# Pooling's running sums on another engine, reversed channel groups and two more residual buffers in a two-layer hybrid decoder on eight cores

**Profiler page.** The page is one execution under the profiler, slowest core; times in us unless marked ns, Lnnn a source line. Parts: engine busy times, 40 slices in busy tenths (PEclk is TensorE's granted clock), DMA queues, the critical chain, the costliest instruction groups (busy, mean ns, idle before and its releaser), DMA issues.

```text
span 4111.8 us, 62548 instructions; the slowest of 8 cores (4098.2 to 4111.8 us)
## 1 busy us (share of the span) xinstructions
PE 3960.4 (96%) x24698; PEld 1973.2 (48%) x25194; DVE 2250.9 (55%) x2998; ACT 883.3 (21%) x1554; POOL 91.2 (2%) x174
## 2 busy tenths in 40 slices
PE   7899999999899999999999999999999999999996
PEld 3444444444444444444444444444444444444443
DVE  3999644443466666611169994444436666663007
ACT  3201311112322232211121122111133222321002
POOL 0000000000000000000000000000000000000000
PEclk8999999999999999999999999999999999999998
DMA  9435544547634343355553334333493343424554
GB/s 220 72 54 76 86 64 66 78 72 156 138 69 85 66 85 69 60 131 125 125 129 68 66 63 88 78 64 65 97 209 78 67 87 66 84 60 101 121 128 139
DMA packets 75649, 385.97 MB, mean 94 GB/s; under 512 B 8288, under 2 KB 28000, under 8 KB 58336
## 3 DMA queue, kind: packets, MB, share of 16 engines
q0 software_dynamic: 24480, 272.90, 36.6%
q1 hardware_dynamic: 32864, 70.41, 5.9%
q10 hardware_dynamic: 18016, 38.62, 3.0%
HBM read 607.13 MB, written 47.67 MB: 159 GB/s over the span
## 4 chain that ended last, share of the span: by engine, by line
PE 85%; DVE 7%; issue 4%; DMA 3%; ACT 1%; SPq 0%; DVEq 0%; ACTq 0%
PE PS L263 38%; PE PS L272 37%; PE PS L273 8%; DVE AR L863 4%; DVE AR L866 3%; PE PS L369 1%; DMA AR<-x 1%; DMA x_d<-AR 1%; DMA AR<-x_d 0%; SPq L1322 0%; ACT AR L716 0%; PE PS L301 0%; ACT AR L744 0%; DVEq L854 0%; ACT L716 0%
## 5 line engine op out<-in xcount | busy, mean ns | idle before, releaser
L272 PE MATMUL PS<-AR 128*128 128x512 bf16 x7751 | 2083.4, 381 | 41.3 <-DVE AR L863 41.3
L263 PE MATMUL PS<-AR 128*128 128x512 bf16 x7922 | 1838.4, 381 | 35.0 <-DVE AR L885 23.0
L273 PE MATMUL PS<-AR 128*128 128x81 bf16 (+2 forms) x8080 | 1614.8, 200 | 18.1 <-issue 0.4
L863 DVE TENSOR_TENSOR AR<-PS,AR 128x512 f32<-128x512 f32 (+5 forms) x1384 | 851.8, 634 | 1423.6 <-PE PS L273 886.9
L272 PEld LDWEIGHTS PS<-AR 128*128 128x128 bf16 x8080 | 786.8, 97 | 1016.2 <-issue 64.2
L263 PEld LDWEIGHTS PS<-AR 128*128 128x128 bf16 x8080 | 758.8, 98 | 923.4 <-issue 41.2
L866 DVE SCALAR_TENSOR_TENSOR AR<-AR 128x1137 f32<-128x1137 f32 (+7 forms) x954 | 929.8, 1014 | 322.3 <-ACT AR L791 280.1
L273 PEld LDWEIGHTS PS<-AR 128*128 128x128 bf16 x8080 | 795.9, 98 | 65.4 <-issue 1.9
L863 DVE TENSOR_TENSOR AR<-AR 128x1105 f32<-128x1105 f32 (+13 forms) x553 | 456.8, 849 | 69.9 <-ACT AR L815 14.7
L716 ACT ACTIVATE AR<-AR 128x512 f32<-128x512 f32 (+1 forms) x256 | 169.2, 664 | 955.6 <-DVE AR L863 954.8
L782 ACT ACTIVATE AR<-AR 128x1137 f32<-128x1137 f32 x176 | 218.9, 1244 | 633.9 <-DVE AR L863 633.8
(11 more groups left out here) (96 smaller groups left out, 473.7 us busy)
## 6 DMA issues: line engine op xcount, KB each, us to landing
AR<-wb POOLq DMA_DIRECT2D x99, 2048.0 KB, 15.3
x_d<-AR ACTq DMA_DIRECT2D x48, 552.5 KB, 11.4
AR<-x_d SPq DMA_DIRECT2D x48, 552.5 KB, 5.4
AR<-wd POOLq DMA_DIRECT2D x16, 1408.0 KB, 11.1
AR<-wd POOLq DMA_DIRECT2D x16, 1152.0 KB, 9.7
AR<-wr POOLq DMA_DIRECT2D x32, 512.0 KB, 6.1
AR<-x SPq DMA_DIRECT2D x16, 552.5 KB, 13.8
AR<-x SPq DMA_DIRECT2D x8, 640.0 KB, 16.4
```

The lines of the kernel that those rows point to most:

```text
L263: i = e.matmul(ps[:, 0:512], lhs(k), rhs(k, o, o + 512), start=k == 0, stop=k == nk - 1)
L272: i = e.matmul(ps[:, 0:512], lhs(k), rhs(k, o + 512, o + 1024), start=k == 0, stop=k == nk - 1)
L273: i = e.matmul(ps[:, 512:593 - o], lhs(k), rhs(k, o + 1024, T), start=k == 0, stop=k == nk - 1)
L863: return D.done(e.tensor_tensor(out=out, in0=in0, in1=in1, op=op), *name)
```

**Starting point.**

| | before |
|---|---|
| median of 3 runs | 4115.02 us (4113.92 to 4451.71) |
| the profiled execution's own time | 4113.35 us |
| span of its slowest core, all cores | 4111.8 us (4098.2 to 4111.8) |
| TensorE (matmul) busy | 3960.4 us, 96% |
| VectorE busy | 2250.9 us, 55% |
| ScalarE busy | 883.3 us, 21% |
| GpSimd busy | 91.2 us, 2% |
| mean granted TensorE clock | 0.987 to 0.989 |

**Computes.**

```python
# per layer (DEPTH = 2, D_MODEL = 2048, branches 512 wide)
xn = rmsnorm(x, norm_mix[l])
a_in, a_gate, g_u, g_v, c_b, c_c, c_h, p_in, gate_logits = split(xn @ w_in[l])
a, st = causal_dwconv(a_in * sigmoid(a_gate), past_conf[l], conf_dw[l])      # 31 taps, mixer A
br_a = silu(layernorm(a, ...)) @ w_branch[l, 0]
u = gelu(g_u)
v = layernorm(gelu(g_v), ...)
br_b = chunk_spatial_gate(u, v, gmlp_ws[l], gmlp_b[l]) @ w_branch[l, 1]      # mixer B
z, st = causal_dwconv(c_c * c_h, past_sconv[l], sconv_dw[l])                 # 3 taps, mixer C
br_c = (c_b * z) @ w_branch[l, 2]
pm, st = multiscale_pool(p_in, past_pool[l], start_pos)                      # mixer D
pm = einsum('btgc,gce->btge', pm.reshape(B, T, 4, 128), pool_w[l]).reshape(B, T, 512) * pool_scale[l]
br_d = pm @ w_branch[l, 3]
g = sigmoid(gate_logits).reshape(B, T, 4, D_MODEL)
merged = g[:, :, 0] * br_a + g[:, :, 1] * br_b + g[:, :, 2] * br_c + g[:, :, 3] * br_d
x = x + merged @ w_o[l]                                                      # the residual
h, st = causal_dwconv(rmsnorm(x, norm_ffn[l]) @ ffn_up[l], past_ffn[l], ffn_dw[l])
x = x + (silu(h_g) * h_v) @ ffn_down[l]

# multiscale_pool: channel group g of 128 channels takes the mean of the last
# 2, 4, 8 or 16 positions (g = 0, 1, 2, 3) and subtracts the input itself
```

**Change tried.** Mixer D's additions move from VectorE to GpSimd (`windows`), which does each as an instruction of its own between its weight loads; VectorE keeps the last scaling and subtraction (`pool_in`) and does it for group c - 1 during product "ch" of group c, and for the last group at the start of the gates. The channel groups of mixers C and D are taken in the order 3, 2, 1, 0, so that the group with four additions is first and the one with a single addition last. The product "gu" 3 comes ahead of the first spatial products "vm" 0, and "pl" stands one product later. The taps of mixer A are dealt out anew (104 instead of 98 before the gates in layer 0). The branch weights are issued one gate weight later. The reload of x has six buffers (XR) instead of four: the two at STO and all four accumulators.

```diff
+CORD = (3, 2, 1, 0)
...
-    XR = [fv(STO, T), fv(STO + T, T), ACC[0], ACC[1]]
+    XR = [fv(STO, T), fv(STO + T, T)] + ACC
...
-    REST = [("gu", 0), ("gu", 1), ("gu", 2), ("vm", 0), ("gu", 3), ("vm", 1), ("cc", 0), ("vm", 2), ("ch", 0),
-            ("vm", 3), ("cb", 0), ("pp", 0), ("cc", 1), ("ch", 1), ("pl", 0), ("cb", 1), ("pp", 1), ("cc", 2),
-            ("ch", 2), ("pl", 1), ("cb", 2), ("pp", 2), ("cc", 3), ("ch", 3), ("pl", 2), ("cb", 3), ("pp", 3)]
+    REST = [("gu", 0), ("gu", 1), ("gu", 2), ("gu", 3), ("vm", 0), ("vm", 1), ("cc", 0), ("vm", 2), ("ch", 0),
+            ("vm", 3), ("cb", 0), ("pp", 0), ("cc", 1), ("ch", 1), ("cb", 1), ("pl", 0), ("pp", 1), ("cc", 2),
+            ("ch", 2), ("cb", 2), ("pl", 1), ("pp", 2), ("cc", 3), ("ch", 3), ("cb", 3), ("pl", 2), ("pp", 3)]
     TAPS = {("ai", 0): 3, ("ag", 1): 4, ("ai", 1): 3, ("ag", 2): 4, ("ai", 2): 3, ("ag", 3): 4, ("ai", 3): 3,
-            ("gu", 2): 4, ("gu", 3): 3, ("cc", 0): 3, ("ch", 0): 1, ("cb", 0): 4, ("pp", 0): 2,
-            ("cc", 1): 3, ("ch", 1): 2, ("cb", 1): 5, ("pp", 1): 1, ("cc", 2): 3, ("ch", 2): 2, ("cb", 2): 5,
-            ("cc", 3): 3, ("ch", 3): 2, ("cb", 3): 5}
+            ("gu", 2): 4, ("gu", 3): 3, ("cc", 0): 3, ("ch", 0): 1, ("cb", 0): 4, ("pp", 0): 4,
+            ("cc", 1): 3, ("ch", 1): 1, ("cb", 1): 4, ("pp", 1): 4, ("cc", 2): 3, ("ch", 2): 1, ("cb", 2): 4,
+            ("pp", 2): 4, ("cc", 3): 3, ("ch", 3): 1, ("cb", 3): 4, ("pp", 3): 3}
...
+            def pool_in(c):                       # VectorE
+                d = CORD[c]
+                src = PT[d % 2]
+                e.wait_ge(s.pool_done, at["win", l, c])
+                if c >= 2:
+                    e.wait_ge(s.pe_done, at["p", "pl", l, c - 2])
...
+                stt(pb[:, 0:TP], src[:, 15:15 + TP], win, PBUF[:, 15:15 + TP], MUL, SUB)
...
                 elif kind == "ch":
...
+                    if c:
+                        pool_in(c - 1)
                     taps(TAPS[kind, c])
...
-                    src = PBUF                    # VectorE, in "pp" of group c
-                    for i in range(c + 1):
-                        sh = 1 << i
-                        lo = 2 * sh - 1
-                        tt(PT[i % 2][:, lo:1360], src[:, lo:1360], src[:, lo - sh:1360 - sh], ADD)
-                        src = PT[i % 2]
-                        own()
...
+            pool_in(3)
             e.wait_ge(s.act_done, at["odp", l, 3])
...
-                            taps((5, 5, 3, 5, 5, 2, 6, 124, 0, 0, 0, 0)[n])
+                            taps((4, 4, 2, 4, 4, 2, 4, 124, 0, 0, 0, 0)[n])
...
+        def windows(l, c):                        # GpSimd
+            e.wait_ge(s.dve_done, at["pb", l, c])
+            e.wait_ge(s.act_done, at["hdc", l, c])
+            src = PBUF
+            for i in range(CORD[c] + 1):
+                sh = 1 << i
+                lo = 2 * sh - 1
+                e.wait_ge(s.pool_done, G.n)
+                G.done(e.tensor_tensor(out=PT[i % 2][:, lo:1360], in0=src[:, lo:1360],
+                                       in1=src[:, lo - sh:1360 - sh], op=ALU.add), "win", l, c)
+                src = PT[i % 2]
...
+            if w == ("CD", l, 3):
+                windows(l, 0)
             if kind == "G":
...
+                if i < 3:
+                    windows(l, i + 1)
+                if i:
+                    branch_weights(l, i - 1)
...
             def x_again(m):
-                if m >= 4:
-                    e.wait_ge(s.xs_landed[m % 4], at["xs", l, m - 4])
-                    e.wait_ge(s.act_done, at["sq", "f%d" % l, "p", m - 4])
+                if m >= 6:
+                    e.wait_ge(s.xs_landed[m % 6], at["xs", l, m - 6])
+                    e.wait_ge(s.act_done, at["sq", "f%d" % l, "p", m - 6])
...
             e.wait_ge(s.dve_done, at["mg", l, "p", 15])
-            x_again(2)
-            x_again(3)
+            for m in range(2, 6):
+                x_again(m)
```

More of the change, by code:

```diff
@@ L375, in pool @@
                 e.wait_ge(s.dve_done, at["pm", l, c])
-                first(("pl", l, c), 0, 1, lambda k: POOLW[:, 4 * l + c, :], lambda k, a, b: PMB[c % 2][:, a:b])
-                rest(("pl", l, c), 0, 1, lambda k: POOLW[:, 4 * l + c, :], lambda k, a, b: PMB[c % 2][:, a:b])
+                pw = POOLW[:, 4 * l + CORD[c], :]
+                first(("pl", l, c), 0, 1, lambda k: pw, lambda k, a, b: PMB[c % 2][:, a:b])
+                rest(("pl", l, c), 0, 1, lambda k: pw, lambda k, a, b: PMB[c % 2][:, a:b])
             def spatial(h):
@@ L524, in scalar_program @@
         OVL = Landed(s.ov_landed, at)
-        XS = [Landed(s.xs_landed[i], at) for i in range(4)]
+        XS = [Landed(s.xs_landed[i], at) for i in range(6)]
         XT = [Landed(s.xt_landed[i], at) for i in range(3)]
@@ L667, in pool_out @@
                     src = pq("pl", l, c)[:, 0:512] if ph == "q" else pp("pl", l, c)[:, 0:593]
-                    dst = MIX[:, 12 + c, 0:512] if ph == "q" else MIX[:, 12 + c, 512:T]
-                    A.done(act(out=dst, in_=src, func=AF.Copy, scale=PRM[:, O_PSC + 4 * l + c:O_PSC + 4 * l + c + 1]),
+                    d = CORD[c]
+                    dst = MIX[:, 12 + d, 0:512] if ph == "q" else MIX[:, 12 + d, 512:T]
+                    A.done(act(out=dst, in_=src, func=AF.Copy, scale=PRM[:, O_PSC + 4 * l + d:O_PSC + 4 * l + d + 1]),
                            "mixd", l, c)
@@ L688, in scalar_program @@
                     own()
-                    A.done(act(out=Z[:, 0:1137], in_=SCB[:, 2:1139], func=AF.Copy,
-                               scale=PRM[:, O_SDW + 12 * l + 3 * c + 2:O_SDW + 12 * l + 3 * c + 3]), "z", l, c)
+                    wc = O_SDW + 12 * l + 3 * CORD[c] + 2
+                    A.done(act(out=Z[:, 0:1137], in_=SCB[:, 2:1139], func=AF.Copy, scale=PRM[:, wc:wc + 1]),
+                           "z", l, c)
                     if ODL.n:
@@ L707, in scalar_program @@
                     own()
-                    ODL.by([e.dma_start(out=od_out[l, c], in_=OD)])
+                    ODL.by([e.dma_start(out=od_out[l, CORD[c]], in_=OD)])
                 elif kind == "pl":
@@ L748, in scalar_program @@
             for m in range(16):
-                b_ = m % 4
+                b_ = m % 6
                 for ph in "qp":
@@ L787, in scalar_program @@
                     if q == 0:
-                        for i in range(4):
+                        for i in range(6):
                             e.wait_ge(s.xs_landed[i], XS[i].n)
@@ L1006, in v_norm @@
                     stt(dst, v, RSV[0:n, jt:jt + 1], GLB[0:n, :], MUL, ADD, *(("vt", l) if jt < 9 else ("v8", l)))
+            def pool_in(c):
+                d = CORD[c]
+                src = PT[d % 2]
+                e.wait_ge(s.pool_done, at["win", l, c])
+                if c >= 2:
+                    e.wait_ge(s.pe_done, at["p", "pl", l, c - 2])
+                own()
+                pb = PMB[c % 2]
+                win = 1.0 / (2 << d)
+                stt(pb[:, 0:TP], src[:, 15:15 + TP], win, PBUF[:, 15:15 + TP], MUL, SUB)
+                pv, pv2 = sv(src[:, 1056:1360], 19)[:, :, 15:19], sv(PBUF[:, 1056:1360], 19)[:, :, 15:19]
+                stt(sv(pb[:, TP:T], 4), pv, win, pv2, MUL, SUB)
+                tmp = PT[(d + 1) % 2][:, 0:16]
+                tt(tmp, src[:, 15:31], INV[:, d, :], MUL)
+                own()
+                tt(pb[:, 0:16], tmp, PBUF[:, 15:31], SUB, "pm", l, c)
             def lin(kind, c, og):
@@ L1057, in vector_program @@
                     own()
-                    w = O_SDW + 12 * l + 3 * c
+                    w = O_SDW + 12 * l + 3 * CORD[c]
                     stt(Z[:, 0:1137], SCB[:, 1:1138], prm(w + 1), Z[:, 0:1137], MUL, ADD)
@@ L1069, in vector_program @@
                         if ph == "q":
-                            tt(MIX[:, 8 + c, 0:512], src, Z[:, 0:512], MUL)
+                            tt(MIX[:, 8 + CORD[c], 0:512], src, Z[:, 0:512], MUL)
                         else:
-                            tt(MIX[:, 8 + c, 512:TP], src[:, 0:TP - 512], Z[:, 512:TP], MUL)
-                            tt(sv(MIX[:, 8 + c, TP:T], 4), sv(src[:, TP - 512:593], 4),
+                            tt(MIX[:, 8 + CORD[c], 512:TP], src[:, 0:TP - 512], Z[:, 512:TP], MUL)
+                            tt(sv(MIX[:, 8 + CORD[c], TP:T], 4), sv(src[:, TP - 512:593], 4),
                                sv(Z[:, 1042:1138], 6)[:, :, 1:5], MUL, "mixc", l, c)
@@ L1090, in vector_program @@
                                "pb", l, c)
-                    e.wait_ge(s.act_done, at["hdc", l, c])
-                    own()
-                    src = PBUF
-                    for i in range(c + 1):
-                        sh = 1 << i
-                        lo = 2 * sh - 1
-                        tt(PT[i % 2][:, lo:1360], src[:, lo:1360], src[:, lo - sh:1360 - sh], ADD)
-                        src = PT[i % 2]
[L1099 to L1110, removed]
                 if kind != "ch" and (kind, c) in TAPS:
```

(44 more changed lines are left out.)

**Forecast.** TensorE was taken to bound nearly the whole span, so only its idle time could be won: 4115 - 8 (reload) - 3 (spatial products) - 4 (mixers C and D) = 4100 us, between 4078 and 4126.

**Effect.** The kernel now needs 0.54% more time.

| | before | after |
|---|---|---|
| comparable executions | 4107.57 to 4115.02 us | 4121.87, 4123.23, 4125.45 and 4168.8 us |
| ratio of comparable executions | 1 | 1.0054, 95% interval 1.0028 to 1.008 |
| spans of cores 0 to 3 in the profiled execution | 4101.2 to 4111.3 us | 4113.6 to 4118.4 us |
| their median | 4105.5 us | 4116.2 us |
| GpSimd's additions | none | 20, 67.8 us |

The change makes the kernel slower; 4100 us were forecast. The medians of their spans differ by 10.7 us, a quarter of a per cent, and that is the difference that is explained here.

The account below looks back on a forecast made before the run.

Parts of the forecast that it names:

- how long VectorE is held: Mixers C and D: GpSimd's additions take 66 us, VectorE held for half, 33 us; some hold-up 60%; 4 us counted won.
- the strongest way to the other side: Mixers C and D: VectorE held for all 66 us of GpSimd's additions, losing 33 net; time 4138 us.
- no hold-up at all: GpSimd's additions do not hold VectorE: 10, 6 and 18 us come off 4115, giving 4081 us.
- the product put ahead: First spatial products: its first part (3.5 us) fills TensorE's wait for VectorE's normalisation; 3 us a layer at most, 3 counted.
- the six more taps: Mixers C and D: six more taps a layer come into the stage but leave the gates.
- The spatial products: First spatial products, two layers: TensorE waits 14.1 us for VectorE's normalisation of 15.25 us; 3 us counted won.
- the prediction's own condition: First spatial products: the gain of 3 us a layer at most requires that VectorE then keep pace.
- The residual's reload: Reload of x, layer 0: two more loads ahead win 8 of the 10.2 us TensorE waits for VectorE.

**Why the prediction was wrong.**

The prediction said 4100 us, faster by 15; comparable executions came out slower, with a ratio of 1.0054 (1.0028 to 1.008), and the median of the core spans in the profiled executions went from 4105.5 to 4116.2 us. Nearly all of that lies in two stretches of each layer: the mixer stage (from near the end of mixer B's v product to the first gate) and the first ten gates behind it. These four stages took 591.4 us before and 606.8 after.

**The main cause: GpSimd's additions hold VectorE for longer than they had taken on it.** Mixer A's taps are instructions of VectorE with two inputs in SBUF. In layer 0 groups of eight that take 5.72 us alone took 15.06, 12.29 and 10.11 us beside four, three and two additions of GpSimd. That held VectorE for 22.5 us, where the additions had cost it 16.3 us before, in a stage in which it was already busy for 178 of 187 us. Without any additions the four stages took 561.8 us. With memsets on GpSimd in the additions' place, for 16.01 instead of 14.62 us in the first group but reading nothing, eight tap instructions took 5.72 us again and the median span was 4080.3 us: against that, the hold costs 36 us of the 4116.2. With the additions put back on VectorE the stages took 600.1 us, so GpSimd's additions are the dearer ones by 6.7. The Trainium skill, "SBUF — State Buffer", section "Who interferes with whom", says that a VectorE instruction with two SBUF inputs contends with a GpSimd one that reads SBUF and not with one that only writes it. The traces agree with both halves: 15.06 us beside additions, 5.72 beside memsets.

**The step that failed: how long VectorE is held.** The prediction took GpSimd's additions as 3.3 us each, 66 us, and VectorE as held for half of them, 33 us, as much as it gives away; weighed with the chance of no hold-up, it counted this part as 4 us won. The additions are 67.8 us in the trace, but that the length came out is luck: an addition with nothing beside it took 2.45 us, 49 us for twenty, and the rest is what the additions themselves were held up beside the taps. VectorE was held for 22.6 us in layer 0 by its busy time against the run without additions; the stages of both layers grew by 45.0 us over those without. The prediction named this as the strongest way to the other side (4138 us if held for all 66 us); the measured size lies between. Its figure for no hold-up at all, 4081 us, lies close to the 4080.3 of the memsets, but by luck too: it starts from 4115, where the median span was 4105.5, and counts 10 us for the reload, where the medians show 2.4, and 6 for the spatial products, where no stage became shorter.

**The second step that failed: the order was counted as a gain or as nothing.** With the additions put back on VectorE and all else as changed, the four stages still took 600.1 us, 8.7 more than before. So the rest of the change by itself turned the forecast gain into a loss: the ratio to before was still 1.0017 (1.0003 to 1.003). The prediction had counted 3 us won for the product put ahead, and let the six more taps cancel between the stage and the gates. These taps stand ahead of the gates (8.6 us of VectorE's time), and behind each group's last product, where GpSimd's additions start, stand two to four more taps than before. Putting these taps back where they were, with the additions on GpSimd, brought the hold down from 22.6 to 12.4 us in layer 0 and the stages from 606.8 to 600.5 us. But with the additions on VectorE the old taps made them 609.0 instead of 600.1: the gates grew by 11.5 us, and the mixer stages fell by only 2.6, since VectorE then waited for TensorE (9.2 us instead of 2.2 in layer 0) between bursts of work. So what a tap costs depends on what runs beside it, no number for "the taps" alone can be given, and whether the additions are better on GpSimd depends on it too: 8.5 us won with the old taps, 6.7 lost with the new ones. Which part of the order makes the 8.7 us is only partly known: 2 us are the product put ahead of the first spatial products. The later place of the additions and of the last step was not tried by itself, nor was the kernel before with nothing but the additions moved, so it stays open whether that alone would have won.

**The spatial products, 3 us counted.** TensorE's wait there fell from 8.9 to 5.4 us on core 0, as forecast (about 3 us in two layers were counted, 6 at most). But the prediction's own condition, that VectorE must then keep pace, was not met: with that product alone put ahead, the mixer stages grew by 1.5 and 0.7 us. The wait that was taken from TensorE in front of a stage that VectorE bounds turned up behind.

**The residual's reload, 8 us counted.** TensorE's wait of 10.2 us was on one core out of eight, and in layer 0 alone. On cores 0 to 3 the stage of the products with W_o had taken 116.7 to 118.8 us in layer 0 and 117.3 to 119.9 in layer 1, and takes 116.7 on all four after: 0 to 3 us a layer. The slowest core of the traced execution (129.4 us there) would gain 12.7 us, but another core ended within 1 us of it (4111.8 and 4111.3 us), so the end would hardly move. The kernel before with six buffers alone had 116.7 us on all cores, but a run with four on the same chip nearly had as well, so their worth stays unsettled, between 0 and 3 us a layer on most cores.

In sum, the medians' 10.7 us are 15.4 in the four stages (6.7 the additions' place, 8.7 the rest of the change in these stages), less 2.4 at the reload, less some 2 in the start and the end, which differ by as much between cores.

**What to carry to other kernels.**

In these runs, work taken from VectorE to GpSimd was free of mutual hold-up only where VectorE's instructions beside it had at most one input in SBUF, or where GpSimd's only wrote; beside instructions with two inputs, price it at VectorE's full wait, read from instructions that grew without any semaphore wait. If such work must go to GpSimd, put products out of PSUM beside it, not the long fill-in work: fewer taps there brought the hold from 22.6 to 12.4 us in layer 0. And read a wait of one core on all cores before counting it as time of the kernel.

**What the runs showed of the hardware.**

Between GpSimd's additions and VectorE's taps it comes to turns: in the changed kernel the first four additions have 3.25, 3.46, 3.45 and 4.03 us, against 2.45 alone, while each of VectorE's long tap parts beside them (1041 columns, 1.29 us) stays as it is and each short part behind it (64 columns, 0.28 us alone) takes 2.46 to 3.04 us, about the length of one addition. With the old taps the turns fall otherwise, and a long part took 4.07 us. VectorE's products from PSUM with one input in SBUF weren't slowed beside additions: with the old taps two took 1.38 us, as elsewhere, and the addition beside them 2.44.

An addition of 1359 columns took 2.45 us on GpSimd with nothing beside it and 1.65 on VectorE (6.59 for four), 1.5 times as long. The Trainium skill, "GPSIMD Engine Reference", section "3.1 Elementwise — side-by-side cycle accounting", has 4497 and 2293 ns for 2048 columns, 1.96 times; the measurement decides here.
